# Adaptive modulation of a transformer layer: weights as the stationary operand, weight pieces contiguous per partition

## The diff under test

The first eight pieces are now the stationary operand, 128 x 128 at a time, and the two vectors are the moving one, 128 x 2: the products come out as columns on partitions. The rows, their copies on ScalarE and their transposes are gone. All 24 pieces of `ada_w` are laid out on the host so that each partition's 2048 values of a piece are contiguous in memory (8 KB) where they were eight runs of 1 KB.

```diff
-                a = ada_col(ADA_PIECES[n])
-                sp.dma_start(ada[at], ada_w[:, a:a + 256].rearrange("(k p) f -> p k f", p=P))\
-                    .then_inc(ada_in[at], 16)
+                a = ada_col(ADA_PIECES[n])
+                sp.dma_start(cut(ada_at[at], KD * 256), ada_w[a // 256]).then_inc(ada_in[at], 16)
...
-            def mod_cols(r):
-
-                pe.wait_ge(mod_rows, r + 1)
-                for j in range(4 * r, 4 * r + 4):
-                    mm = nc.tensor.transpose(bank(4, 2, 2 * j), mrow[0:2, j * P:(j + 1) * P], ident[0:2, 0:2])
-                return mm
...
             for q in range(8):
-                r = q // 2
                 pe.wait_ge(ada_in[q], 16)
-                if q == 6:
-                    pe.wait_ge(mod_rows, 1)
-                for k in range(KD):
-                    mm = nc.tensor.matmul(bank(5 + r % 3, 256, 256 * (q % 2))[0:2, :], sc[:, k:16:8], ada[q][:, k, :],
-                                          start=k == 0, stop=k == KD - 1)
+                for s in range(2):
+                    for k in range(KD):
+                        mm = nc.tensor.matmul(bank(4, 2, 2 * (2 * q + s)), ada[q][:, k, P * s:P * (s + 1)], sc[:, k:16:8],
+                                              start=k == 0, stop=k == KD - 1)
                 mm.then_inc(ada_used, 1)
-                if q in (3, 5):
-                    mod_cols(r - 1)
-            mod_cols(2)
-            mod_cols(3).then_inc(mod_sum, 1)
...
-            for r in range(4):
-                act.wait_ge(ada_used, 2 * r + 2)
-                nc.scalar.copy(mrow[0:2, 512 * r:512 * (r + 1)], bank(5 + r % 3)[0:2, :]).then_inc(mod_rows, 1)
...
-            dve.wait_ge(mod_sum, 1)
+            dve.wait_ge(ada_used, 8)
...
+    arrays["ada_w"] = np.ascontiguousarray(
+        arrays["ada_w"].reshape(KD, P, 24, 256).transpose(2, 1, 0, 3).reshape(24, P, KD * 256))
```

More of the change, by code:

```diff
@@ L286, in build @@
                    for n in range(count)]
-        mrow = cut(OE, 2 * D)
         ada_ones = cut(OE + NT * QKV + 3 * 256, P)
@@ L406, in build @@
         ada_summed = sem("ada_summed")
-        mod_sum = sem("mod_sum")
-        mod_rows = sem("mod_rows")
         mod_ready = sem("mod_ready")
```

## The computation

```python
mod_l = jnp.split((jax.nn.silu(c) @ ada_w[l] + ada_b[l])[:, None, :], 6, axis=-1)
mod_c = jnp.split(jax.nn.silu(c_ctx) @ ada_w[l] + ada_b[l], 6, axis=-1)
...
pl = _modulate(zl, mod_l[0], mod_l[1]) @ w_in[l]      # _layernorm(z) * (1 + scale) + shift
hc = _modulate(zc, mod_c[0], mod_c[1])
...
# attention, pooling and convolution branches, output projection
zl = _post_norm(zl, _mix_out(att_l, pl, *mix_p), mod_l[2], ln1_g[l], ln1_b[l])
zl = _post_norm(zl, _moe(_modulate(zl, mod_l[3], mod_l[4]), *moe_p), mod_l[5], ln2_g[l], ln2_b[l])
```

## Where the time went without the edit

| | |
|---|---|
| median of three runs | 1490.48 us |
| profiled execution, its own time | 1489.38 us |
| its span | 1487.5 us |
| PE (TensorE matmul) busy | 1362.6 us, 92% |
| PEld (TensorE weight load) busy | 1056.1 us, 71% |
| DVE (VectorE) busy | 919.5 us, 62% |
| ACT (ScalarE) busy | 547.4 us, 37% |
| mean granted TensorE clock | 0.973 of full speed |

### Its profile

The page is one execution under the profiler, slowest core; times in us unless marked ns, Lnnn a source line. Parts: engine busy times, 40 slices in busy tenths (PEclk is TensorE's granted clock), DMA queues, the critical chain, the costliest instruction groups (busy, mean ns, idle before and its releaser), DMA issues.

```text
span 1487.5 us, 22964 instructions
## 1 busy us (share of the span) xinstructions
PE 1362.6 (92%) x7717; PEld 1056.1 (71%) x7718; DVE 919.5 (62%) x1654; ACT 547.4 (37%) x1033; POOL 459.8 (31%) x587
## 2 busy tenths in 40 slices
PE   5999997999999999999999999999999999999950
PEld 1546554776777766777535789999899999999950
DVE  5379787677676775678658555444555545454436
ACT  0300235777677767522220333222332322232212
POOL 1000259233243332155500223323323323323327
PEclk9999997999999999999999999999999999999985
DMA  9844310000000010701244699767898887784553
GB/s 321 311 139 144 113 32 1 1 0 1 1 1 9 20 43 8 268 29 43 105 178 156 231 369 382 219 195 248 257 350 261 249 285 213 226 268 86 106 149 153
DMA packets 71815, 229.51 MB, mean 154 GB/s; under 512 B 6301, under 2 KB 35350, under 8 KB 59414
## 3 DMA queue, kind: packets, MB, share of 16 engines
q1 hardware_dynamic: 55862, 170.67, 30.4%
q0 software_dynamic: 15904, 58.20, 16.7%
HBM read 187.96 MB, written 42.47 MB: 155 GB/s over the span
## 4 chain that ended last, share of the span: by engine, by line
PE 72%; DVE 11%; DMA 6%; ACT 4%; POOL 3%; issue 3%; SPq 1%; POOLq 0%; ACTq 0%; DVEq 0%
PE psum L713 23%; PE psum L724 9%; DMA arena<-zn_rows,id_in 5%; PE psum L627 4%; PE psum L1271 4%; PE psum L694 3%; PE psum L1288 3%; PE psum L599 2%; PE psum L1464 2%; PE psum L1424 2%; PE psum L1448 2%; PE psum L1467 2%; PE psum L1449 2%; PE psum L1450 2%; PE psum L1465 2%
## 5 line engine op out<-in xcount | busy, mean ns | idle before, releaser
L713 PEld LDWEIGHTS psum<-arena 128*128 128x128 f32 x2688 | 305.0, 192 | 10.5 <-issue 8.1
L713 PE MATMUL psum<-arena 128*128 128x128 f32 x2688 | 307.9, 275 | 2.9 <-issue 2.3
L800 ACT ACTIVATE arena<-psum 128x128 f32<-128x128 f32 x108 | 30.0, 278 | 367.2 <-PE psum L713 367.2
L724 PE MATMUL psum<-parts 128*128 128x512 f32 x648 | 161.5, 398 | 0.0
L724 PEld LDWEIGHTS psum<-parts 128*128 128x128 f32 x648 | 117.7, 188 | 22.3
L1027 DVE SCALAR_TENSOR_TENSOR arena<-psum,w_now,gates 128x512 f32<-128x512 f32 x110 | 77.5, 746 | 82.7 <-DMA acc_rows<-arena,id_out 70.1
L1607 ACT ACTIVATE arena<-psum 128x512 f32<-128x512 f32 x160 | 95.5, 597 | 79.1 <-PE psum L1450 75.6
L1045 DVE TENSOR_TENSOR arena<-psum,arena 128x128 f32<-128x128 f32 x108 | 31.5, 291 | 142.8 <-ACT arena L800 137.3
L2049 POOL TENSOR_TENSOR prob_parts<-arena,prob_parts 128x512 fp32r<-128x512 f32 x43 | 60.7, 1412 | 157.3 <-ACT prob_parts L1609 157.3
L780 ACT ACTIVATE arena<-psum,mod 128x128 f32<-128x128 f32 x220 | 82.9, 457 | 65.3 <-PE psum L694 65.3
L1135 POOL DMA_INDIRECT acc_rows<-arena,id_out x54 | 89.7, 1661 | 27.2 <-issue 27.2
(11 more groups left out here) (288 smaller groups left out, 2508.1 us busy)
## 6 DMA issues: line engine op xcount, KB each, us to landing
arena<-in_exp_w SPq DMA_DIRECT2D x72, 1024.0 KB, 9.5
arena_b<-in_exp_w SPq DMA_DIRECT2D x24, 1024.0 KB, 9.1
arena<-in_ada_w SPq DMA_DIRECT2D x19, 1024.0 KB, 5.2
arena_b<-in_ada_w SPq DMA_DIRECT2D x5, 1024.0 KB, 12.3
arena<-in_x SPq DMA_DIRECT2D x2, 2048.0 KB, 15.2
arena_b<-in_x SPq DMA_DIRECT2D x8, 512.0 KB, 6.8
zn_rows<-arena SPq DMA_DIRECT2D x8, 512.0 KB, 2.6
acc_rows<-arena_b SPq DMA_DIRECT2D x8, 512.0 KB, 2.8
```

The costliest lines, as they stand in the source:

```text
L713: mm = nc.tensor.matmul(bank(f, P, m * P), w[:, k, f * P:(f + 1) * P], xeT[:, k, :], start=k == 0, stop=k == KD - 1)
L724: mm = nc.tensor.matmul(bank(4 + h), a[:, k, :], w[:, k, HALVES[h]], start=k == 0 and term == 0, stop=k == 1 and term == 2)
```

## A guess before measuring

From 29.06 us TensorE's products over the pieces were taken as the bound. At 1.2 GHz they end at 68 instead of 51 us, transposes add 2 us, little comes back: about 17 us more, 1507 us, range 1484 to 1512 us.

## Measured

The kernel now needs 0.88% more time.

The changed kernel takes 1503.95 us (median of four runs, 1502.63 to 1506.48) where the kernel before, on the same chip, takes 1490.93 us: 13.0 us more, a ratio of 1.0088 with a 95% interval of 1.0066 to 1.0109. The profiled execution spans 1502.1 us.

A forecast was written before the change was run, and what follows sets the result against it.

The forecast's parts named there:

- the slow clock: TensorE during the modulation: clock stays at 1.2 GHz, a piece takes about 6.8 us, kernel 1507 us; chance of slower 0.55.
- the full clock: TensorE during the modulation at full speed: a piece takes about 3.5 to 3.8 us, some 3 us saved; chance of faster 0.22.
- the case it held likelier: Modulation on TensorE: clock stays at the 1.2 GHz level, about 17 us more, 1507 us; chance of slower 0.55.
- That the products are no cheaper at full clock: Modulation products: 32 records loading 128 columns to stream two take about 3.5 to 3.8 us per piece, against 3.5 us before.
- That the clock stays low: TensorE during the whole modulation: two columns streamed per load leave the clock at 1.2 GHz, a piece takes about 6.8 us.
- The duration of the modulation: Six pieces behind 27.6 us, about 6.8 us each, end at about 68 us instead of 51 us.
- That the rows' transposes and copies are worth 1.7 us: Modulation chain: removing row transposes and ScalarE's copies takes away 0.34 us twice, 0.42 us and 0.58 us, some 1.7 us.
- The transposes behind: Tokens' transposes after the modulation: they begin at the slow clock and cost another 2 us.
- The gain from the contiguous layout: Loading of the pieces by DMA: contiguous pieces may arrive faster, perhaps 1.5 us by 29 us.
- The case named as the strongest other way: TensorE during the modulation: weight loads keep the clock at 2.4 GHz, 1487 us, 3 us less; chance of faster 0.22.
- That the rest gives little back: Stages after the modulation: mostly TensorE's chain, which gives back little of the delay, leaving about 17 us more.

## Afterwards

### Why the prediction was right

The kernel became slower by 13.0 us, 1490.93 to 1503.95 us. The main cause is TensorE's clock, which stays at 1.2 GHz for the whole modulation because its products stream only two columns per weight load. With the same loads and sums but 128 columns streamed per load (the wide moving operand) the kernel took 1489.6 us, a ratio of 1.0002 to the kernel before, and five pieces took 18.13 us instead of 34.29 us.

Forecast were 1507 us, in a range of 1484 to 1512 us. The range was made to hold the slow clock and the full clock alike, so that the time lies in it says little; what speaks for the prediction is that the case it held likelier came true by the mechanism it named.

- **That the products are no cheaper at full clock: right.** Per piece, 16 records of 256 columns take 3.5 us before. Records that load 128 columns and stream two take 105 to 107 ns each at full clock: 38 of them in 4.00 us with eight wide products put ahead, and 16 of them from 14.44 to 16.15 us with one wide product put before every group of eight. That makes 3.4 us for the 32 records of a piece. The load sets the pace, as 128 columns streamed behind it take 113 ns, so narrowing the stream saves nothing. The Trainium skill, page "TensorE: Matmul & The Clock Gate", section "LDWEIGHTS (loading the stationary operand)", gives the load as columns / 1.2 in ns, an estimate of 107 ns for 128. The pace of the records agrees at a granted clock of 1.00, and at 0.50 it is 214 ns; a single load's own record reads longer, since the records overlap, 192 ns on average with the wide moving operand.
- **That the clock stays low: right, and this is the step that decided.** It was inferred from the kernel before, where the granted clock was 0.50 behind a gap and rose while wide operands streamed. In the changed kernel the column of the granted clock reads 1.00 for these 72 us, but the pace is 214 ns. With eight wide products put ahead of the first piece, the profile shows the clock fall from 1.00 to 0.50 under two-column products that never paused, and stay there for 34 us. The same page's section "What's actually happening" says that the default is the slow level and that activity releases it. This holds for the trace only with the addition that an engine whose records fill 34.00 of 34.00 us can still be at the slow level.
- **The duration of the modulation: right.** Forecast was an end at about 68 us, from 6.8 us per piece; measured are 6.85 us and 68.45 us.
- **That the rows' transposes and copies are worth 1.7 us: right.** From the third piece's landing to the tokens' transposes it was 22.74 us before (29.06 to 51.80), of which the products took 7.07, 7.00 and 7.01 us; the rest is 1.66 us.
- **The transposes behind: too large.** Forecast were 2 us for their slow start. From the first start of the tokens' transposes to that of the input projection it is 10.55 us (68.32 to 78.87) instead of 9.62 us (51.80 to 61.42), 0.9 us more.
- **The gain from the contiguous layout: right in size, and small.** The third piece lands 1.7 us earlier. In the changed kernel this counts, since TensorE is the slower one there: with the old layout the tokens' transposes began 1.9 us later, at 70.19 us, and the kernel took 1506.1 us instead of 1504.0 us, a difference that four runs of each don't tell from noise. But with the products of before the layout alone gained nothing, 1490.6 us, a ratio of 0.9999: TensorE waited longer, 3.96 us, and found its clock at 0.50, which cost 2.5 us (9.58 instead of 7.07 us). The case named as the strongest other way, 3 us less with the clock held, was a little generous: the kernel with the wide moving operand is nearest to it, and came out level. It was 2.6 us ahead when the input projection began and 0.7 us ahead at the shared expert; the attention between them took 2.0 us longer, at a granted clock of 0.92 instead of 0.96 in its last 42 us.
- **That the rest gives little back: this is the term that was mis-sized.** The prediction's own terms make 19 us, 17 for the products and 2 for the transposes, and it put down 17 without saying where the other 2 go. Measured are 17.5 us when the input projection begins (78.87 against 61.42 us); 17.5 us are there at 802.8 us, when the shared expert ends, 13.9 us when the last routed expert starts, and 13.0 us in the medians. From the one to the other it was 626.6 us before (802.8 to 1429.4) and 623.0 us after (820.3 to 1443.3). With two-column products and the old layout it was 623.4 us, with eight wide products ahead 624.6 us, with one wide product before every group of eight 625.5 us, with only the layout changed 627.0 us, and with the wide moving operand 627.6 us, each in one profiled execution. TensorE stood idle in that stage for 18.5 us before and 17.0 us after, so waits are less than half of the 3.6 us. Why it is shorter in the four delayed kernels was not tried and stays open.

### What to carry to other kernels

Turning a matrix-vector product around so that the matrix is the stationary operand saved no TensorE time here, in float32: the loads of a piece took 3.4 us at full clock where its products had taken 3.5 us, and with nothing wide beside them the clock stayed at half. If the layout of the result makes the turn worth it, try to stream the vector repeated to 128 columns: behind a 128-column load that cost almost nothing here (113 against 107 ns per record, and one copy to repeat the vector) and kept the full clock. And judge the clock by the pace of a known instruction, not by the busy share: TensorE was 100% busy at half speed.

### What was not expected of the hardware

- One 512-column product ahead of every eight two-column ones did not raise the clock: granted 0.50 over 63 us, kernel 1529.9 us. This dose of filler work was worse than none.
- With only the layout of the pieces changed, a piece that lands 1.5 us earlier made the next stage start 1.0 us later, through a wait of 3.96 us and a clock of 0.50 behind it. A wait of 3.75 us at the same place in the run with the wide moving operand left the pace at 113 ns; two such waits can end differently.
- In these traces the granted clock reads 1.00 up to its first recorded change, even where the pace is half: in the changed kernel 32 two-column records took 6.96 us at "1.00", and with the wide moving operand the first piece took 5.23 us and the second 3.84 us, both at "1.00". So the mean granted clock of the changed kernel, 0.975, is no lower than the 0.973 of the kernel before.
- In the 7 us behind the landing of the third piece, DMA moved 348 GB/s with runs of 1 KB in the kernel before; with runs of 8 KB, and nothing else changed, it moved 420 GB/s from 33 to 37 us, while pieces were still in flight.
